# Loading order at the start, and the order of output units and final steps at the end, of a hybrid attention layer

## The edit

At the start, the gain vector `g` is loaded by ScalarE's queue instead of ahead of chunk 0 on SyncE's. ScalarE runs a one-column square before any data has come. The first two weight units are loaded in halves of 256 KB; the second halves follow chunk 1. Chunk 0 is split in two halves of 512 tokens on ScalarE and VectorE, and its squares are taken after the first two weight pieces.

In the sparse heads' steps from 3 to 8, three output units are split and projected instead of two, the middle one between the values and the next scores. This leaves 12 units behind the last step instead of 18. The last head's unit for output columns 1024 to 2047 is moved from next to last to the sixth from the end, its turn to unit 23, and the split of its turned result to unit 26. The partial add of the residual moves from step 6 to step 5.

At the end, the two column blocks of that part are added and multiplied by the final gain while five units are still to be projected. Three blocks are scaled on VectorE by a tensor_scalar and one on ScalarE, instead of two on each.

```diff
-            sp.dma_start(g[:], a["norm_g"]).then_inc(g_in, 16)
             for i, item in enumerate(RAW_ITEMS):
+                if item == ("x", 2):
+                    for u in range(2):
+                        sp.dma_start(raw_of(("w", u))[0][:, PIECE:UNIT], source("w", u)[:, PIECE:UNIT]).then_inc(second_in, 16)
...
-                if item[0] == "w":
+                if item in (("w", 0), ("w", 1)):
+                    src, dst = src[:, 0:PIECE], raw[r][:, 0:PIECE]
+                elif item[0] == "w":
                     dst = raw[r][:, 0:unit_width(item[1])]
...
-                if kind == "x":
+                if (kind, n) == ("x", 0):
+                    nc.scalar.activation(y_hi[:, n, 0:HALF], src[:, 0:HALF], ACT.Copy, scale=g[:, n:n + 1]).then_inc(first_half, 1)
+                    nc.scalar.activation(y_hi[:, n, HALF:SEQ], src[:, HALF:SEQ], ACT.Copy, scale=g[:, n:n + 1]).then_inc(hi_made, 1)
+                elif kind == "x":
...
-                    dst = squares[n % 2] if n else sumsq
-                    nc.scalar.activation(dst[:], src[:], ACT.Square).then_inc(sq_made, 1)
+                    if n == 1:
+                        act.wait_ge(first_half, 2)
+                    nc.scalar.activation(squares[n % 2][:], src[:], ACT.Square).then_inc(sq_made, 1)
...
+            act.dma_start(g[:], a["norm_g"]).then_inc(g_in, 16)
+            act.wait_ge(ones_set, 1)
+            nc.scalar.activation(squares[1][:, 0:1], ones[:, 0:1], ACT.Square).then_inc(first_half, 1)
             act.wait_ge(g_in, 16)
...
+                if (kind, n) == ("p", 1):
+                    nc.scalar.activation(sumsq[:], raw_of(("x", 0))[0][:], ACT.Square).then_inc(sq_made, 1)
...
+                if (kind, n) == ("x", 0):
+                    dve.wait_ge(first_half, 2)
+                    nc.vector.scalar_tensor_tensor(y_lo[:, 0, 0:HALF], src[:, 0:HALF], g[:, 0:1], y_hi[:, 0, 0:HALF].bitcast(F32),
+                                                   ALU.mult, ALU.subtract)
+                    dve.wait_ge(hi_made, 1)
+                    nc.vector.scalar_tensor_tensor(y_lo[:, 0, HALF:SEQ], src[:, HALF:SEQ], g[:, 0:1], y_hi[:, 0, HALF:SEQ].bitcast(F32),
+                                                   ALU.mult, ALU.subtract).then_inc(lo_made, 1)
+                    return
...
-LAST_M_AT = 2 * DSA_HEADS + 3
+LAST_M_AT = 23
+SPLIT_LAST_AT = 26
+AHEAD = 2
...
-             + [(0, p) for p in range(DSA_HEADS - 1)] + [(1, DSA_HEADS - 1), (0, DSA_HEADS - 1)])
+             + [(0, p) for p in range(3)] + [(1, DSA_HEADS - 1)] + [(0, p) for p in range(3, DSA_HEADS)])
+PART_DONE = OUT_UNITS.index((1, DSA_HEADS - 1)) + 1
...
-ADD_AT = SB_UNITS // 2 + 2
+ADD_AT = 5
+def units_of(t):
+    return range(2 + 3 * (t - 3), 2 + 3 * (t - 2))
...
         for t in range(3, DSA_HEADS + 1):
-            split_out(2 * t - 2)
-            split_out(2 * t - 1)
+            for u in units_of(t):
+                split_out(u + AHEAD)
...
-            project_out(2 * (t - 2))
+            first, second, third = units_of(t)
+            project_out(first)
             value(t - 1)
+            project_out(second)
             if t + 1 < DSA_HEADS:
                 score(t + 1)
             turn_m(t - 2)
-            project_out(2 * (t - 2) + 1)
-        for u in range(2 * (DSA_HEADS - 1), len(OUT_UNITS)):
+            project_out(third)
+        for u in range(units_of(DSA_HEADS)[-1] + 1, len(OUT_UNITS)):
...
-        dve.wait_ge(self.wo_used, len(OUT_UNITS) - 1)
+        dve.wait_ge(self.wo_used, PART_DONE)
         add(2)
         add(3)
+        gain(0)
+        gain(1)
         dve.wait_ge(self.half_used, 1)
         add(0)
         dve.wait_ge(self.wo_used, len(OUT_UNITS))
         add(1)
-        gain(0)
+        gain(2)
...
-        for c in OUT_ORDER[2:]:
-            cols = slice(c * HALF, (c + 1) * HALF)
-            nc.vector.scalar_tensor_tensor(y[:, cols], x2[:, cols], rstd[:, last], self.final_g[:, cols],
-                                           ALU.mult, ALU.mult).then_inc(self.normed[1], 1)
+        for n in range(3):
+            cols = slice(OUT_ORDER[n] * HALF, (OUT_ORDER[n] + 1) * HALF)
+            dve.wait_ge(self.gained, n + 1)
+            nc.vector.tensor_scalar(y[:, cols], y[:, cols], rstd[:, last], None, ALU.mult).then_inc(self.normed[1], 1)
```

More of the change, by code:

```diff
@@ L396, in project @@
         sq_summed = sem("sq_summed")
+        first_half, second_in = sem("first_half"), sem("second_in")
         own_scaled = sem("own_scaled")
@@ L658, in split_hi @@
                     act.wait_ge(came_in, count)
+                    if item[1] < 2 and cols.start:
+                        act.wait_ge(second_in, 32)
                     if n >= SPLIT:
@@ L1759, in sync @@
             load_out(u)
-        for n in (2, 3):
+        for n in (0, 1):
             c = OUT_ORDER[n]
-            sp.wait_ge(self.normed[1], n % 2 + 1)
+            sp.wait_ge(self.normed[1], n + 1)
             sp.dma_start(self.out[:, c * HALF:(c + 1) * HALF], self.y[:, c * HALF:(c + 1) * HALF]).then_inc(self.stored, 16)
@@ L1856, in scalar @@
             split_m(t - 2)
-        for u in range(2 * DSA_HEADS, len(OUT_UNITS)):
-            if u == LAST_M_AT + 1:
+        for u in range(units_of(DSA_HEADS)[-1] + AHEAD + 1, len(OUT_UNITS)):
+            if u == SPLIT_LAST_AT:
                 split_m(DSA_HEADS - 1)
@@ L1866, in scalar @@
                                  accum_out=self.parts[:, c:c + 1]).then_inc(self.last_squared, 1)
-        last = slice(PASSES, PASSES + 1)
+        c = OUT_ORDER[3]
+        cols = slice(c * HALF, (c + 1) * HALF)
+        act.wait_ge(self.gained, 4)
         act.wait_ge(self.rooted, DSA_HEADS + 2)
[L1869 to L1874, removed]
+        nc.scalar.activation(self.y[:, cols], self.y[:, cols], ACT.Copy, scale=self.rstd[:, PASSES:PASSES + 1]).then_inc(self.normed[0], 1)
+        act.wait_ge(self.normed[0], 1)
+        act.dma_start(self.out[:, cols], self.y[:, cols]).then_inc(self.stored, 16)
+        act.wait_ge(self.normed[1], 3)
+        c = OUT_ORDER[2]
+        act.dma_start(self.out[:, c * HALF:(c + 1) * HALF], self.y[:, c * HALF:(c + 1) * HALF]).then_inc(self.stored, 16)
     def split_keys_low(self, dve, s):
@@ L2028, in vector @@
         nc.vector.tensor_scalar(self.var[:, last], self.ssq[:, last], 1.0 / D_MODEL, EPS, ALU.mult, ALU.add).then_inc(self.var_made, 1)
-        gain(1)
+        gain(3)
         dve.wait_ge(self.rooted, DSA_HEADS + 2)
-        for c in OUT_ORDER[2:]:
-            cols = slice(c * HALF, (c + 1) * HALF)
-            nc.vector.scalar_tensor_tensor(y[:, cols], x2[:, cols], rstd[:, last], self.final_g[:, cols],
-                                           ALU.mult, ALU.mult).then_inc(self.normed[1], 1)
+        for n in range(3):
+            cols = slice(OUT_ORDER[n] * HALF, (OUT_ORDER[n] + 1) * HALF)
+            dve.wait_ge(self.gained, n + 1)
+            nc.vector.tensor_scalar(y[:, cols], y[:, cols], rstd[:, last], None, ALU.mult).then_inc(self.normed[1], 1)
     def turn_queries(self, pe):
```

## The program it belongs to

```python
h = rmsnorm(x, norm_g[layer])
proj = jnp.einsum('bsd,de->bse', h, w_in[layer])
...
o_sb = head_rmsnorm(o_sb, sb_out_g[layer]) * jax.nn.silu(sb_gate)
...
o_dsa = head_rmsnorm(o_dsa, dsa_out_g[layer]) * jax.nn.silu(dsa_gate)
mixed = jnp.concatenate([o_sb, o_dsa], axis=-1)
x = x + jnp.einsum('bse,ed->bsd', mixed, w_out[layer]).astype(x.dtype)
return rmsnorm(x, final_g)
```

## The kernel as it stood

| what | value |
|---|---|
| time, median of 2 runs | 685.7 us (683.22 to 688.18) |
| profiled execution, its own time | 668.05 us |
| profiled execution, span of the slowest core | 666.1 us (cores 659.1 to 666.1) |
| busy: PE, PEld, DVE, ACT, POOL | 95%, 81%, 74%, 53%, 14% of the span |
| DMA | 128.15 MB, mean 192 GB/s |
| chain that ended last: PE, issue, DVE, DMA, ACT | 79%, 6%, 6%, 5%, 3% |

### One profiled run, no edit

The page is one execution under the profiler, slowest core; times in us unless marked ns, Lnnn a source line. Parts: engine busy times, 40 slices in busy tenths (PEclk is TensorE's granted clock), DMA queues, the critical chain, the costliest instruction groups (busy, mean ns, idle before and its releaser), DMA issues.

```text
span 666.1 us, 9200 instructions; the slowest of 8 cores (659.1 to 666.1 us)
## 1 busy us (share of the span) xinstructions
PE 631.9 (95%) x3468; PEld 541.8 (81%) x3468; DVE 495.3 (74%) x686; ACT 351.4 (53%) x510; POOL 94.0 (14%) x84
## 2 busy tenths in 40 slices
PE   3999999999999999999999999999999999889993
PEld 2888677877788898899888889989999999777873
DVE  3887876687666666647656579869989899888784
ACT  5785765677666643524344534643533333754663
POOL 2000100000000010031100000142252842100000
PEclk9999999999999999969999999999999999999998
DMA  7867999989999986563602114349453311773581
GB/s 226 255 179 247 287 294 269 297 240 279 326 293 304 275 252 179 158 182 96 206 31 81 47 49 156 113 128 332 164 191 135 127 64 52 231 286 127 185 289 63
DMA packets 40843, 128.15 MB, mean 192 GB/s; under 512 B 4432, under 2 KB 10720, under 8 KB 40288
## 3 DMA queue, kind: packets, MB, share of 16 engines
q1 hardware_dynamic: 36800, 114.45, 54.4%
q0 software_dynamic: 3712, 12.60, 6.2%
q10 hardware_dynamic: 288, 0.52, 0.2%
HBM read 115.76 MB, written 11.80 MB: 191 GB/s over the span
## 4 chain that ended last, share of the span: by engine, by line
PE 79%; issue 6%; DVE 6%; DMA 5%; ACT 3%; POOLq 0%; ACTq 0%; POOL 0%; SPq 0%; DVEq 0%
PE acc L1082 9%; PE acc L1083 9%; PE acc L1084 9%; PE acc L1595 5%; PE acc L1598 5%; PE acc L1597 5%; PE quad L1090 4%; PE quad L1091 4%; PE quad L1092 4%; PE quad L1609 3%; PE a_o_ps L2099 2%; DVE w_lo L828 2%; DMA folded<-fold_out 2%; PE quad L1211 2%; PE quad L1210 2%
## 5 line engine op out<-in xcount | busy, mean ns | idle before, releaser
L828 DVE TENSOR_TENSOR w_lo<-raw,w_hi 128x512 fp32r<-128x512 f32 x178 | 119.8, 690 | 56.6 <-ACT w_hi L661 55.6
L661 ACT ACTIVATE w_hi<-raw 128x512 fp32r<-128x512 f32 x178 | 109.1, 629 | 94.2 <-PE acc L1084 53.0
L1082 PE MATMUL acc<-y_hi,w_hi 128*128 128x512 f32 (+3 forms) x288 | 106.3, 369 | 12.1 <-DVE w_lo L828 12.1
L1083 PE MATMUL acc<-y_lo,w_hi 128*128 128x512 f32 (+3 forms) x288 | 105.0, 365 | 0.0
L1084 PE MATMUL acc<-y_hi,w_lo 128*128 128x512 f32 (+3 forms) x288 | 105.0, 364 | 0.0
L1082 PEld LDWEIGHTS acc<-y_hi,w_hi 128*128 128x128 f32 x288 | 54.7, 190 | 22.5 <-DVE w_lo L828 11.9
L1090 PE MATMUL quad<-w_hi,own_hi 128*128 128x512 f32 x160 | 64.7, 404 | 2.7 <-DVE w_lo L828 2.7
L1092 PE MATMUL quad<-w_hi,own_lo 128*128 128x512 f32 x160 | 63.3, 396 | 0.0
L1091 PE MATMUL quad<-w_lo,own_hi 128*128 128x512 f32 x160 | 63.2, 395 | 0.0
L1083 PEld LDWEIGHTS acc<-y_lo,w_hi 128*128 128x128 f32 x288 | 54.7, 190 | 8.8
L1084 PEld LDWEIGHTS acc<-y_hi,w_lo 128*128 128x128 f32 x288 | 54.6, 190 | 8.6
(11 more groups left out here) (307 smaller groups left out, 1472.7 us busy)
## 6 DMA issues: line engine op xcount, KB each, us to landing
raw<-in_w_own SPq DMA_DIRECT2D x54, 512.0 KB, 7.0
a_wo_raw<-in_w_out SPq DMA_DIRECT2D x32, 512.0 KB, 5.1
raw<-in_w_fold SPq DMA_DIRECT2D x16, 512.0 KB, 5.7
left<-in_w_own SPq DMA_DIRECT2D x13, 512.0 KB, 7.7
share<-in_w_own SPq DMA_DIRECT2D x13, 512.0 KB, 5.8
folded<-fold_out POOLq DMA_DIRECT2D x8, 768.0 KB, 5.5
raw<-folded SPq DMA_DIRECT2D x12, 512.0 KB, 3.9
raw<-in_x_t SPq DMA_DIRECT2D x11, 512.0 KB, 6.3
```

The costliest lines, as they stand in the source:

```text
L661: nc.scalar.activation(w_hi[r][:, 0:width], src[:, cols], ACT.Copy).then_inc(hi_made, 1)
L828: nc.vector.tensor_tensor(w_lo[r][:, 0:width], src[:, cols], w_hi[r][:, 0:width].bitcast(F32), ALU.subtract).then_inc(lo_made, 1)
L1082: nc.tensor.matmul(out, w_hi[r][:, cols], y_hi[:, k, toks], start=k == 0, stop=False)
L1083: nc.tensor.matmul(out, w_hi[r][:, cols], y_lo[:, k, toks], start=False, stop=False)
```

## Timing with the edit

The edit saved 0.88% of the run time.

| what | before | after |
|---|---|---|
| time, median of 10 and 11 runs | 685.45 us (670.02 to 690.6) | 664.16 us (662.83 to 682.92) |
| ratio of undisturbed runs, after to before, 95% interval | | 0.9912 (0.9882 to 0.9942) |
| profiled execution, span of the slowest core | 666.1 us | 663.5 us |
| all cores of the profiled execution, mean span | 662.69 us | 660.03 us |

The ratio is the result, 0.9% or about 5.9 us (3.9 to 7.9); it rests on the two runs of before near 670 us and ten of after. The experiments are judged by marks in their traces.

A forecast was written before the change was run, and what follows sets the result against it. TensorE, busy 95% of the span, was taken to bound the kernel. Start 2.3, steps 1.3 and end 1.5 us summed to 5.1 us, 685.7 to 680.6 us; predicted 680.5 us, range 672 to 686.5.

The forecast's parts named there:

- the same three terms: Whole kernel: 2.3 us from the start, 1.3 us in the steps, 1.5 us at the end; sum 5.1 us, 0.7%.
- The start: Before the first matmul: it begins at 8.8 us instead of 11.17, and TensorE keeps most of this, 2.3 us.
- The steps: Three units instead of two: work moves into the steps, TensorE's total stays the same; only a wait of 1.28 us goes.
- some 0.2 us before each: In the steps: TensorE's waits of some 0.2 us before each values product stay, ended by the same copies and mix.
- The feared limit: Six steps: VectorE's chain becomes the limit, each waits about 1.2 us; 7.2 lost against 5.1 gained, some 688 us.
- The wait of 1.28 us: Behind the steps: the last head's split holds back the following units' low parts; this wait goes, 1.3 us.
- The end: After the last matmul: inverse root 0.9 us sooner, three tensor_scalars of about 1.2 us replace two ScalarE rounds; 1.5 us in all.

## Afterwards

### Why the prediction was right in the change and wrong in the level

The kernel became faster by 0.9% (0.9882 to 0.9942 as ratio), because TensorE starts 2.1 to 2.6 us sooner, no longer waits 1.28 us for the last head's split, and the end after its last matmul is 1.0 to 1.2 us shorter; no matmul was saved. The prediction gave 5.1 us or 0.7% by the same three terms. The result in the same terms is 4.2 to 4.7 us (1.6 to 2.1 kept of the start, 1.34 in the last steps, 1.24 at the end), so the start and the end were put somewhat too high. This is near the lower edge of what the ratio allows (3.9 us), and the cores bear it out: over all runs, counting only dies whose four cores kept a mean granted clock over 0.975, the cores without a dip of the clock took 661.25 us before (11 cores) and 657.32 after (44), those with the dip that is told below 665.94 (9) and 661.54 (48), so 3.9 and 4.4 us less (errors 0.4 and 0.3).

- **The level.** The predicted 680.5 us, with its range of 672 to 686.5, was the change's gain taken off 685.7 us, the median of two runs. The median after was 664.16 us, outside the range, but of the 21 us between the medians only some 6 are the change's by the ratio of 0.9912. The step that failed is the base: the profiled execution beside those two runs took 668.05 us, 17 us less than their median, and the range should have covered it.

- **The start: 2.3 us predicted, right to its error at the first chunks.** The first matmul was put at 8.8 us and came at 8.56 us, mean of 8 cores, from 11.26. At the first matmul of chunk 2 the lead is 2.34 us in the two profiles and 2.25 pooled over 32 and 16 cores (16.92 against 19.18). The parts weigh otherwise than a look at the first matmul tells. With the first weights loaded whole again the first matmul was 0.76 us later than with the full new start and that of chunk 2 1.54 us later; with the table load put back behind chunk 0, 0.97 and 0.52 us. At the first matmul the two can't be told apart (errors 0.4), but the halved weights are the larger part of what lasts (errors 0.3), because 512 KB less stand ahead of chunk 1, which landed at 9.4 to 10.9 us with halves and at 11.4 to 13.4 with whole units. The moved squares and the earlier issue of chunk 0 were not tried alone. One cost was left out of the prediction: loaded by ScalarE, the gain vector landed some 0.2 us behind chunk 0, and ScalarE's first work on the chunk waited for it.

- **ScalarE's table load** took 1.28 us before and after; only its place changed, from behind chunk 0's landing at 6.41 us to 1.19 us. The Trainium skill, ScalarE: Activation LUTs, section "What ACT_TABLE_LOAD costs", gives about 1283 ns for the load itself; the trace agrees.

- **The steps: no gain from the third unit, as predicted, and a small loss that was not.** Moving work from behind the steps into them leaves TensorE's total and the waits before the values products as they were: 0.17 us before most of them, but 1.49 before the third, which the prediction's "some 0.2 us before each" passes over. With two units in a step and all else as after, the stretch from the second values product to the last matmul took 73.85 us, against 74.06 after. The feared limit, VectorE as the end of each step, did not come.

- **The wait of 1.28 us: right.** VectorE took its splits in the program's order, and one split that waited for the last head's turned result stood ahead of the low parts that TensorE needed. With that split alone moved three units later, in the kernel before, TensorE's idle time there fell from 1.28 us to 0 and the stretch from 75.4 to 73.85 us.

- **The end: 1.5 us predicted, 1.0 to 1.2 measured.** The inverse root is done 1.0 us sooner after the last matmul (3.01 us instead of 4.02; 0.9 predicted), and the last store is issued 1.66 us sooner. The step that failed is to count the last store's issue as the end. The four stores of 256 KB were issued within 1.2 us before and within 0.8 us after, and from the last issue to the end of the span it took 4.3 us before and 5.0 after, means over 8 cores; over four executions of kernels with the old end and four with the new it is 4.39 and 4.79 us (error of the difference 0.13). With the old end put back into the kernel after, the time from the last matmul to the end went from 9.33 to 10.37 us, and over the four executions of each it is 10.39 us with the old end and 9.15 with the new. That the stores land more slowly because they stand closer together fits these times but was not tried alone.

What stays open is whether the start's lead shrinks between 140 and 275 us: 2.0 us at the 601st matmul, 1.6 at the 1301st, with errors of 0.3 and 0.5. And the gains of the parts stand on marks within the traces, as the total time of no kernel with one part alone was sure enough to show 1 to 2 us.

### What to carry to other kernels

On an engine that works in order, look for the one operation that waits for a late result and stands ahead of work that is ready: moving it three places was worth as much here (1.55 us) as the whole rebuilding of the steps around it (1.34). A faster start is to be read where the stream settles, here at the third chunk, and not at the first matmul: bytes taken from ahead of the second chunk were still worth 1.5 us there, time taken from ahead of the first 0.5. At the end, count to the landing of the last store, and set a predicted change as a ratio on a base whose runs you have compared with the profiled execution.

### What the runs showed of the hardware that was not expected

A small load issued at the same moment on another queue landed behind the large one. The gain vector of 8 KB, ahead of chunk 0 on SyncE's queue, landed at 2.3 to 3.1 us; issued by ScalarE at 0.75 us, at the same time as chunk 0 by SyncE, it landed at 4.6 to 6.8 us, some 0.2 us after chunk 0 on every core, and ScalarE had to wait for it. The Trainium skill, DMA: Bandwidth & Descriptors, section "Issuing engines are not separate DMA queues", says that transfers issued by ScalarE and SyncE run on the same 16 DMA engines and interleave, so a second issuer saves only the time to issue. The trace agrees: chunk 0 was issued 0.44 us sooner, and the small load was not served first.

Chunk 0 landed at 4.4 to 4.7 us on four cores and at 5.8 to 6.6 us on the other four in the execution after, though issued at 0.75 us on all; before, at 6.2 to 6.8 us on all eight.

At 279 to 284 us the granted clock fell to half, 1.2 GHz, for 10.2 us (13.7 on one core) on three of eight cores before and on five of eight after. Busy time by window after, of a core with the fall and of one without (window, length, busy us of PE, PEld, DVE, ACT, POOL with counts, granted clock, DMA share, GB/s):

```profile
core 6 of [0, 1, 2, 3, 4, 5, 6, 7], span 663.5 us
...
283.80:294.00 10.20, 10.20 (x42) 9.53 (x42) 6.39 (x14) 3.27 (x6) 5.40 (x9) 0.50 0.65 203
...
core 0 of [0, 1, 2, 3, 4, 5, 6, 7], span 656.3 us
...
283.80:294.00 10.20, 10.20 (x72) 9.45 (x71) 4.70 (x8) 3.91 (x7) 2.63 (x5) 1.00 0.74 244
```

Core 6 did 42 matmuls at 0.50. Core 0 did 72 at full clock, but it was 3.7 us further in the program; over the same stretch of the program, from 280.1 us on, it did 66. A core with the fall ended some 4 us later (661.54 against 657.32 us after), as much as the change is worth; the slowest core of both profiled executions is one with it. TensorE had one idle stretch 1 to 2.2 us ahead of it, 1.14 us long before and 1.45 after, on cores with the fall and without it alike; what decides is not shown.
